# Fourth x tile loaded first, output weights issued in spaced pieces, LayerNorm rows spread by TensorE, and a reordered border, in an eight-core encoder step

**Profiler page.** One profiled execution on the slowest core, in us unless ns is written; L12 is line 12 of the kernel. 1 busy time (PEld: TensorE's weight loads), 2 busy tenths in 40 slices (PEclk: granted clock), 3 DMA queues, 4 the chain that ended last, 5 costly groups with the idle time before them and its releaser, 6 DMA issues.

```text
span 758.5 us, 14588 instructions; the slowest of 8 cores (755.1 to 758.5 us)
## 1 busy us (share of the span) xinstructions
PE 724.9 (96%) x4410; PEld 364.2 (48%) x4410; DVE 383.1 (51%) x943; ACT 276.9 (37%) x612; POOL 439.1 (58%) x554
## 2 busy tenths in 40 slices
PE   5887999999999999999999999999999999999995
PEld 2433455555555545554455554455554445445452
DVE  0376888998899885432221132221122222765756
ACT  1426656665665545252112211112221212433341
POOL 7253688788788887748343433323542223666664
PEclk8999999999999999999999999999999999999998
DMA  9999777789678698633970554100573000111213
GB/s 154 181 241 260 145 145 141 163 181 179 145 173 163 128 115 154 98 67 36 175 117 1 57 73 67 28 1 1 58 108 58 0 1 1 57 56 64 84 57 138
DMA packets 113884, 77.21 MB, mean 102 GB/s; under 512 B 78992, under 2 KB 99024, under 8 KB 113808
## 3 DMA queue, kind: packets, MB, share of 16 engines
q0 software_dynamic: 25776, 27.53, 25.1%
q1 hardware_dynamic: 81984, 32.10, 20.8%
q10 hardware_dynamic: 6048, 16.64, 7.5%
HBM read 71.57 MB, written 9.47 MB: 107 GB/s over the span
## 4 chain that ended last, share of the span: by engine, by line
PE 78%; DMA 12%; DVE 3%; POOL 3%; issue 3%; ACT 1%; DVEq 0%; POOLq 0%; ACTq 0%; SPq 0%
PE pb L892 27%; PE pb L859 27%; PE pb L477 15%; PE pb L728 6%; DMA WA<-w_in 6%; DMA WA<-w_up 3%; DMA x1T<-x1bf 2%; DMA mixT<-mix_tm 1%; PE pb L636 1%; PE pb L678 1%; DVE yacc L1499 1%; POOL WA L1665 1%; DVE ylst L1505 0%; POOL qk_tm L1674 0%; PE pb L869 0%
## 5 line engine op out<-in xcount | busy, mean ns | idle before, releaser
L1887 POOL TENSOR_TENSOR hT<-hr 128x384 bf16<-128x384 bf16 (+2 forms) x160 | 140.5, 881 | 209.2 <-ACT hr L1115 208.5
L859 PE MATMUL pb<-x1T,WA 128*128 128x384 bf16 (+2 forms) x1120 | 201.4, 339 | 3.0 <-DMA x1T<-x1bf 1.6
L1115 ACT ACTIVATE hr<-pb 128x384 bf16<-128x384 f32 (+2 forms) x160 | 82.7, 518 | 283.1 <-PE pb L859 279.4
L477 PE MATMUL pb<-WA,xT 128*128 128x512 bf16 (+1 forms) x768 | 168.4, 366 | 2.6 <-ACT v L1064 1.5
L1499 DVE TENSOR_TENSOR yacc<-yacc,pb 128x512 f32<-128x512 f32 x90 | 61.7, 686 | 193.2 <-PE pb L892 193.1
L859 PEld LDWEIGHTS pb<-x1T,WA 128*128 128x128 bf16 x1120 | 108.5, 98 | 93.6 <-issue 7.4
L892 PE MATMUL pb<-WB,hT 128*128 128x512 bf16 x512 | 113.0, 379 | 0.0
L892 PE MATMUL pb<-WA,hT 128*128 128x512 bf16 x512 | 113.0, 379 | 0.0
L477 PEld LDWEIGHTS pb<-WA,xT 128*128 128x128 bf16 x768 | 71.3, 98 | 73.8 <-issue 9.2
L892 PEld LDWEIGHTS pb<-WA,hT 128*128 128x128 bf16 x512 | 50.1, 98 | 59.7
L892 PEld LDWEIGHTS pb<-WB,hT 128*128 128x128 bf16 x512 | 50.1, 98 | 59.7
(11 more groups left out here) (180 smaller groups left out, 791.9 us busy)
## 6 DMA issues: line engine op xcount, KB each, us to landing
yacc<-xp ACTq DMA_DIRECT2D x16, 512.0 KB, 6.2
y_p<-yacc SPq DMA_DIRECT2D x15, 512.0 KB, 2.7
WA<-w_up POOLq DMA_DIRECT2D x14, 512.0 KB, 11.6
yacc<-xpt ACTq DMA_DIRECT2D x13, 512.0 KB, 5.1
WA<-w_in POOLq DMA_DIRECT2D x4, 1024.0 KB, 33.4
WA<-w_down POOLq DMA_DIRECT2D x8, 512.0 KB, 7.4
WB<-w_down POOLq DMA_DIRECT2D x8, 512.0 KB, 8.2
yacc<-w_out POOLq DMA_DIRECT2D x2, 1024.0 KB, 47.6
```

The source lines that it names most:

```text
L477: ins = pe.matmul(PB[bank_of(s, name)][proj_rows(s, name), 0:c1 - c0], lhsT=x_of(s)[:, kc, 0:R], rhs=w_in_sb(name)[:, kc, :], start=(kc == ...
L859: ins = pe.matmul(PB[up_bank(fc)][:, 0:ncol], lhsT=wup(bi, fc // 2)[:, kc, fc % 2 * 128:fc % 2 * 128 + 128], rhs=x1T[b][:, kc, :], start=( ...
L1115: act.activation(hr[n % 2][:, 0:ncol], PB[up_bank(fc)][:, 0:ncol], AF.Relu).then_inc(a_hr, 1)
L1887: TT(hT[u % 2][:, fc, 0:ncol], hr[n % 2][:, 0:ncol], hr[n % 2][:, 0:ncol], op=ALU.mult).then_inc(g_hT, 1)
```

**Starting point.**

| what | value |
|---|---|
| median of 3 runs | 760.42 us (758.51 to 761.51) |
| profiled execution, its own time | 760.0 us |
| span of the slowest core (core 3) | 758.5 us; the cores 755.1 to 758.5 us |
| PE busy | 724.9 us, 96% of the span |
| DVE, ACT, POOL busy | 51%, 37%, 58% |
| chain that ended last | PE 78%, DMA 12%, DVE 3%, POOL 3% |
| PE busy in 0 to 20, 20 to 40, 40 to 60, 60 to 80, 80 to 100 us | 11.00, 17.88, 16.60, 15.25, 18.80 us |
| PE busy in 280 to 320 us | 38.23 of 40 us |
| DMA share in 20 to 80 us | 1.02 to 1.07; 0.66 in 80 to 100 us |
| DVE TENSOR_TENSOR of 128x512 f32, mean | 686 ns |
| issue to landing of the lnw_b and lnb_b broadcasts (issued at 13.95 and 14.49 us) | 56.1 and 60.0 us |

**Computes.**

```python
def reference_layer(x, ...):
    rq, rk, rv, rg, sq, sk, sv = in_proj(x, pos, w_in)          # 1024 -> 2816, rotary on q and k
    o_ret, s_new = retention(rq, rk, rv, state)                 # 4 heads of 128, decay, chunk-wise state
    mix = concat([silu(rg) * groupnorm(o_ret) * ret_gn_w,
                  sliding_window_softmax(sq, sk, sv, sinks)])   # 8 query heads, 2 kv heads of 64, window 128
    x = layer_norm(ALPHA * x + mix @ w_out, ln1_w, ln1_b)
    h = square(relu(x @ w_up))                                  # 1024 -> 4096
    return layer_norm(ALPHA * x + h @ w_down, ln2_w, ln2_b)
```

**Modification.**

1. The fourth x tile (xpt[2], for s = 3) is issued by ScalarE's queue right after the last input weights have landed, instead of by SyncE behind its other entries.
2. The output weights are no longer issued in one row at the start by GpSimd, but in four pieces: two by ScalarE, two by GpSimd, between computations from v_decay(0) on. ScalarE scales all four parts of the first half in step 2, where it scaled two in step 1 and two in step 2.
3. The LayerNorm weight and bias are loaded as two rows of one partition. VectorE splits the 2048 f32 values into three bf16 parts (four operations), TensorE multiplies a row of ones with them (12 products of 512 columns, K = 1) ahead of the first projection, and ScalarE copies the four banks to lnw_b and lnb_b.
4. The mixed rows of step 0 are transposed by TensorE; the projections sq and skv of step 3 go ahead of the loop.
5. At the border: the last retention scores use bank 2, the output projections, copies, residuals, LayerNorm pieces and GroupNorm product stand in another order, and the first three pieces of w_up are issued at the end of step 14, after one wait for skv of step 16.

```diff
+        ln_row = yacc[0:1, 4:6, :].rearrange("p t d -> p (t d)")
+        ln_rest = yacc[0:1, 2:4, :].rearrange("p t d -> p (t d)")
+        ln_part = [a.bitcast(BF16) for a in (lnw_b[0:1, :], lnb_b[0:1, :], yacc[0:1, 4, :])]
+        LN_BANKS = (2, 5, 6, 7)
...
+        def sc_bank(s):
+            return 2 if s == NS - 1 else B_SC
...
-                if s >= 1:
+                if s == NS - 1:
+                    pe.wait_ge(v_tr, TR["o14"])
+                elif s >= 1:
                     pe.wait_ge(v_S, n_kv(s - 1))
-                if s >= 3:
+                if 3 <= s < NS - 1:
                     pe.wait_ge(v_oadd, 2 * (s - 3) + 2)
                 for h in range(4):
-                    ins = pe.matmul(PB[B_SC][0:R, h * 128:h * 128 + R], lhsT=qkT[p][:, 4 + h, 0:R], rhs=qkT[p][:, h, 0:R],
+                    ins = pe.matmul(PB[sc_bank(s)][0:R, h * 128:h * 128 + R], lhsT=qkT[p][:, 4 + h, 0:R], rhs=qkT[p][:, h, 0:R],
...
+            def mix_first():
+                pe.wait_ge(g_mix, 1)
+                pe.wait_ge(v_rq, 3)
+                transposes(7, mix_tm, 64, 4)
+
+            def ln_rows():
+
+                pe.wait_ge(v_lnp, 4)
+                for c in range(4):
+                    for i in range(3):
+                        ins = pe.matmul(PB[LN_BANKS[c]][:, :], lhsT=WB[0:1, 0:128], rhs=ln_part[i][:, c * 512:(c + 1) * 512],
+                                        start=(i == 0), stop=(i == 2))
+                    ins.then_inc(p_ln, 1)
...
             idle_products(24)
+            ln_rows()
             first_s(0)
+            pe.wait_ge(a_ln, 4)
             idle_products(3)
...
+            proj_sq(3)
             ret_outputs(1)
+            mix_first()
+            proj_skv(3)
...
                 if u == 0 and fcs[0] == 0:
                     pe.wait_ge(v_gate, NS)
-                    pe.wait_ge(v_tr, TR["o14"])
+                    pe.wait_ge(v_mask, NS)
...
-                if nxt:
+                if nxt and s >= 3:
                     proj_sq(s + 1)
                     proj_skv(s + 1)
                 swa_scores(s, 0)
                 if not nxt:
-                    o_last(NS - 3)
                     out_proj(NS - 3, (0,))
-                if nxt:
+                if s == 2:
+                    proj_q(s + 1)
                     swa_values(s - 1)
-                if nxt:
+                elif nxt:
...
+                    swa_values(s - 1)
                     proj_q(s + 1)
                 ret_scores(s)
...
                 if s == NS - 2:
                     sq_last()
-                if nxt:
-                    out_proj(s - 2)
                 if s == NS - 2:
+                    out_proj(s - 2, (0,))
                     P_next_to_last(0)
                     P_next_to_last(1)
+                    out_proj(s - 2, (1,))
+                    o_last(NS - 3)
                     qk_last()
+                elif nxt:
+                    out_proj(s - 2)
             mlp_up(0, range(0, 4))
...
+            def load_w_out(i):
+                act.dma_start(out=yacc[:, 8 + 2 * i:10 + 2 * i, :],
+                              in_=w_out[256 * i:256 * i + 256, :].rearrange("(k p) m -> p k m", p=128)).then_inc(d_wof[i], 16)
...
+            act.wait_ge(p_ln, 4)
+            for c in range(4):
+                act.copy((lnw_b, lnb_b)[c // 2][:, c % 2 * 512:c % 2 * 512 + 512], PB[LN_BANKS[c]][:, :]).then_inc(a_ln, 1)
...
+            act.wait_ge(d_win["vg"][1], 16)
+            act.dma_start(out=yacc[:, 2, :], in_=xpt[2]).then_inc(d_xt[1], 16)
             act.wait_ge(d_ctab, 16)
             v_decay(0)
+            load_w_out(0)
...
+                if s == 2:
+                    scale_w_out(range(0, 2))
                 if s >= 2:
                     exps(s, 0)
-                if s >= 3:
+                if 3 <= s < NS - 1:
                     ln_normalise(s - 3)
                 if s + 2 < NS:
                     x_cast(s + 2)
                 next_loads(s)
-                if s <= 2:
-                    scale_w_out(range(2 * s - 2, 2 * s))
-                if s >= 2:
+                if s == 1:
+                    load_w_out(1)
+                if s == 2:
+                    scale_w_out(range(2, 4))
+                if 2 <= s < NS - 1:
...
+                if fc == 0:
+                    exps(NS - 1, 1)
                 if fc == 1:
                     sink_exp(NS - 1)
-            ln_normalise(NS - 3)
-            x1_cast(BLK[2][0])
+                if fc == 5:
+                    ln_normalise(NS - 4)
             for u in range(1, NU):
                 for fc in range(8):
                     relu(u, fc)
+                    if u == 1 and fc == 1:
+                        ln_normalise(NS - 3)
+                    if u == 1 and fc == 3:
+                        x1_cast(BLK[2][0])
...
+            def ln_split():
+
+                dve.wait_ge(d_ln1, 32)
+                dve.tensor_copy(ln_part[0], ln_row).then_inc(v_lnp, 1)
+                dve.wait_ge(v_lnp, 1)
+                TT(ln_rest, ln_row, ln_part[0], op=ALU.subtract).then_inc(v_lnp, 1)
+                dve.wait_ge(v_lnp, 2)
+                dve.tensor_copy(ln_part[1], ln_rest).then_inc(v_lnp, 1)
+                dve.wait_ge(v_lnp, 3)
+                TT(ln_part[2], ln_rest, ln_part[1], op=ALU.subtract).then_inc(v_lnp, 1)
...
+            ln_split()
             rope_sq(0)
...
-            row_max(1, 1)
...
+            gate(2)
             state_update(1)
             gn_stats(1)
-            gate(2)
             gn_gate(1)
+            mix_first_copy()
...
-                if s == NS - 1:
-                    residual(NS - 4)
                 if nxt:
                     values_normalise(s - 1)
                     rope_sk(s + 1)
                     rope_q(s + 1)
                 ret_mask(s)
+                if not nxt:
+                    residual_adds(NS - 4)
+                    state_update(s)
                 row_max(s, 1)
                 if nxt:
                     rope_k(s + 1)
-                state_update(s)
+                    state_update(s)
                 gn_stats(s)
                 if nxt:
                     gate(s + 1)
                     sq_last_copy()
                     P_next_copy(0)
                     P_next_copy(1)
+                    o_copy(NS - 3)
                     qk_last_copy()
-                    o_copy(NS - 3)
+                elif nxt:
+                    residual(s - 2)
                 else:
-                    residual(s - 2)
+                    residual_stats(NS - 4)
+                    residual_adds(NS - 3)
             values_normalise(NS - 2)
             P_copy(0)
             P_copy(1)
+            residual_stats(NS - 3)
...
+            def load_w_out(g):
+                pool.dma_start(out=Wo[64 * g:64 * g + 64, 4:8, :],
+                               in_=w_out[512 + g * 256:768 + g * 256, :].rearrange("(r d) m -> d r m", d=64)).then_inc(d_wo, 16)
+
             def first_weights(name):
                 pool.wait_ge(p_proj, NGRP * (NS - 1) + GROUPS.index(name) + 1)
                 if name == "skv":
                     load_up(0, 0)
                     load_up(0, 1)
-                elif name == "q":
...
-            for i in range(2):
-                pool.dma_start(out=yacc[:, 8 + 2 * i:10 + 2 * i, :],
-                               in_=w_out[256 * i:256 * i + 256, :].rearrange("(k p) m -> p k m", p=128)).then_inc(d_wof[i], 16)
-            for g in range(2):
-                pool.dma_start(out=Wo[64 * g:64 * g + 64, 4:8, :],
-                               in_=w_out[512 + g * 256:768 + g * 256, :].rearrange("(r d) m -> d r m", d=64)).then_inc(d_wo, 16)
-            pool.dma_start(out=lnw_b[:, :], in_=ln1w.broadcast_to([128, D])).then_inc(d_ln1, 16)
-            pool.dma_start(out=lnb_b[:, :], in_=ln1b.broadcast_to([128, D])).then_inc(d_ln1, 16)
             pool.wait_ge(d_ctab, 16)
...
             state_scale(0)
+            load_w_out(0)
             gn_rstd(0)
             mix(0)
+            load_w_out(1)
             gn_rstd(1)
             mix(1)
...
-                if s == NS - 2:
-                    first_weights("skv")
                 short_sums(s + 1)
                 rope_q(s + 1)
                 if 3 <= s < NS - 2:
                     ln_weight(s - 3)
-                if s == NS - 2:
-                    first_weights("q")
                 rope_k(s + 1)
                 if s == NS - 2:
                     first_weights("k")
                     ln_weight(s - 3)
                 sink_logits(s)
                 gn_rstd(s)
+                if s == NS - 3:
+                    first_weights("skv")
                 if s >= 3:
                     ln_bias(s - 3)
                 mix(s)
             state_scale(NS - 1)
-            ln_rstd(NS - 4)
...
-            square(0, 0)
-            square(0, 1)
-            mix(NS - 1)
-            square(0, 2)
-            ln_rstd(NS - 3)
-            for fc in range(3, 8):
```

(50 more changed lines are left out.)

**Predicted.** The prediction took TensorE to bound the kernel, busy 725 of 758.5 us, so only its idle time could be saved. Its terms +4.5 - 4 - 1.5 = -1 us took 760.4 to 759.4 us, range 752.5 to 765.5 us.

**Effect.** Run time went up by 1.5%.

| | before | after |
|---|---|---|
| median of 4 runs | 760.38 us (758.51 to 761.51) | 771.67 us (769.82 to 772.69) |
| span of the slowest core | 758.5 us (core 3) | 769.4 us (core 2) |
| PE busy | 724.9 us | 725.9 us |

The ratio is 1.0150 (95% interval 1.0125 to 1.0176): the kernel is 11.3 us slower. TensorE's work is nearly the same, so nearly all of the loss is waiting. In some executions the cores of one die run at a lower clock and take longer; every ratio in this document leaves these executions out, while a time in us is the median of all.

The account below looks back on a forecast made before the run.

Parts of the forecast that it names:

- +4.5 us at the start: Kernel start: LayerNorm rows, split and 12 products ahead of the first projection, counted as 4.5 us delay at the last input weights.
- -4 us in 40 to 80 us: After the last input weights: 4 us of TensorE's 8 us idle saved, as the fourth x tile no longer queues.
- -1.5 us at the border: Border, 280 to 320 us: 1.5 us saved of 1.8 us TensorE idle.
- waits for the next weights: Start, behind the delayed first projection: about 1 us of the delay comes back in these waits.
- a warmer clock: Start: perhaps 2 us of the first projection's delay comes back through TensorE's clock.
- two waits seen in the trace before: Behind the fourth x tile, after the input weights: waits of 1.03 and 1.49 us that should go.
- The two small waits counted there: Border: waits of 0.85 and 0.52 us, part of 1.8 us idle in 280 to 320 us.
- The strongest way to the slow side: Step 0's output projection late on top of the whole start delay, 766 us; chance of a slower kernel 0.22.

**Why the prediction was wrong.**

The prediction was 759.4 us, no clear change, with a range of 752.5 to 765.5 us; the kernel took 771.67 us against 760.38 us before (ratio 1.0150). Its sum was +4.5 us at the start, -4 us in 40 to 80 us, nothing behind that, and -1.5 us at the border. On the slowest core the trace has 0.8 us behind at step 0's output projection (the first two terms together), another 6.5 us up to step 12's, 5.0 us at the border, and 1.4 us back in the MLP, 10.9 us in all.

**The main cause** is two waits that the change puts into in-order programs (programs in which a statement waits until all ahead of it are done). First, TensorE's program now waits for the split LayerNorm rows ahead of the first projection: TensorE idles until 18.8 us, 3 us longer than the input weights ask, and then runs 12 products in 5.2 us. With the rows loaded by broadcast DMAs as before, the rest of the change kept, 6.2 us came back (ratio 1.0069 instead of 1.0150). Second, GpSimd's program waits, at the end of step 14, 4.53 us for a projection of step 16, before it issues the first w_up pieces and before it computes what step 15 needs; TensorE then waits 4.29 us at 285 us. With both parts undone the kernel took 761.23 us (ratio 0.9994), so the whole loss is gone. The second wait, with the loads behind it, was worth 5.7 us once the first was undone (ratio 0.9994 instead of 1.0069); 6.2 and 5.7 us make the whole 11.9 us. Undone alone it gave only 2.9 us (ratio 1.0112, 1.0092 to 1.0132, against 1.0125 to 1.0176 for the whole change): the first MLP unit started 6.5 us earlier by the median of the cores, but on the slowest core the MLP units then waited 3.9 us for ScalarE's relu and 2.3 us for a transpose.

**The start delay came out close to its forecast, in part by luck.** Rows landing at about 12.5 us, the split ending near 20 us and the first projection starting near 24 us were the steps; they came at 11, 18.65 and 24.0 us. The 12 products were put at 4 us, from the pace of the first projection before, and took 5.2 us; the split ended early by about as much. The split's two subtractions took 2.29 and 2.28 us for 2048 values. The Trainium skill, "VectorE: DVE Perf Modes", section "The TRN2 errata — SBUF-src ops pay a fixed extra latency per instruction", gives 2291 ns as measured for a float32 addition of two tensors of 2048 values, and the trace agrees. Of the 8.3 us at the first projection 1 us was to come back in waits for the next weights and 2 us from a warmer clock, which leaves 5.3 us and not the 4.5 us that were counted; the trace has 5.5 us. The waits for further input weights did go (1.3 us before, none after). The 2 us from the clock are shown by no run: the first 16 products of the projections took 4.7 us (granted clock 0.60) instead of 5.1 us (0.54). Keeping the LayerNorm work and moving it behind the first projection gave 5.2 us back (ratio 1.0082), which shows that the place was most of the cost.

**The gain in 55 to 80 us was forecast well in its size.** It was put at 4 us, of which 2.5 us were two waits seen in the trace before and the rest a guess. The slowest core is 5.5 us behind at 53 to 58 us and 0.8 us behind at step 0's output projection, so 4.7 us were gained; by the median of the cores it is 4.0 us. With the two bad parts undone that projection starts at 75.6 us, against 78.9 us in the kernel before. Both waits are gone. Whether the earlier x tile, the later output weights or the missing broadcasts brought the gain was not run apart.

**The step that failed is the border,** taken as -1.5 us. The two small waits counted there (0.85 and 0.52 us) did go, but the stretch from step 12's output projection to the first MLP unit grew from 27.6 to 32.6 us. The prediction looked only at what the new order removes and gave the moved wait no term. In the diff the loads stand behind a wait for the skv projection of step 16, moved one step up and ahead of the LayerNorm bias and the GroupNorm product. In the trace before, GpSimd computed in 261.2 to 266.8 us, while that projection ended at 264.7 us; nobody waited for it. Moved to 261.2 us the same wait would have been about 3.5 us long (an estimate from these two times). In the kernel after, GpSimd is free at 268.05 us and the projection ends at about 272 us. Ahead of the rotary sums stand the same 7 us of work as before, and 2.8 us of issue instead of 1.9 us. The wait and the added load could be read from the trace before and the diff.

**A second step failed in size: what comes after 80 us.** The sum took the state at 80 us as carried unchanged. Between step 0's and step 12's output projection the slowest core lost 6.5 us more (0.8 to 7.3 us behind). By the median of the eight cores it is 2.9 us (1.8 to 4.7 us behind), so the slowest core lost more than most. One wait is on every core: TensorE waits 1.5 to 3.0 us for the transposed q and k of step 3, which no core did before. The others differ: on the slowest core 1.6 us for a transpose of P and 3.2 us in three waits of the same products, which the profile puts down to ScalarE's copies of the values; four cores have none of 0.5 us or more. The spans went from 755.1 to 758.5 us before to 763.3 to 769.4 us after. With the two bad parts undone the wait for q and k stays on all eight cores (1.2 to 3.7 us): of 3.3 us gained at step 0's output projection 1.5 us are left at step 12's. SyncE's order of transposes in step 3 looked like the reason. With that order put back alone the kernel took 769.35 us (ratio 1.0121, an interval that overlaps the whole change's): the wait for q and k shrank to 0.4 us or less on all cores, and six cores had one of 1.4 to 2.3 us for the transposed P, where three had one before this edit. With it put back on top of the two other parts the kernel took 761.90 us instead of 761.23 us, and the wait moved to the transposed keys. What holds these transposes up is open.

**The good parts end at nothing.** With the two bad parts undone the first MLP unit starts 3.5 us earlier than in the kernel before, but the first down unit only 0.9 us, and the time is the same in the end. The sum credited its gains of 4 and 1.5 us in full, but at a ratio of 0.9994 (0.9971 to 1.0018) at most some 2 us of them can be left. The slowest core waits 4.0 us for ScalarE's relu and 2.9 us for a transpose of normalised rows; the kernel before had 1.5 and 1.6 us. The relu's wait is longer on all eight cores (2.3 to 4.6 us instead of 1.5 to 2.2 us), the transpose's stands on two cores only. The border's new order of those engines was not run apart, so that it causes these waits is argued, not shown.

The strongest way to the slow side named in the prediction, a late output projection, was the wrong one: step 0's output projection waited 0.23 us only, and that for VectorE. The 766 us given for that way were not added up from terms.

**What to carry to other kernels.**

When a wait moves up in an in-order program, ask what then stands behind it: read the time at which the engine reaches the new place, the time at which the awaited work ends, and add all that the program owes after it. Work for later that is put ahead of the first critical operation costs its whole chain (load, split, products), not just its own busy time: 6.2 us here, against about 1 us for the same work behind it, which is within the noise. A wait removed in one stage can give nothing in the end: look for the next wait behind it.

**What the runs showed of the hardware.**

TensorE's granted clock was 0.50 (1.2 GHz) during the LayerNorm products, after 7.9 us idle, and they started 0.42 us apart; behind the first projection, at a granted clock of 0.92 (2.4 GHz for most of the time), the same products started 0.22 us apart. The Trainium skill, "TensorE: Matmul & The Clock Gate", section "Wait — 56ns, not 53.3ns?", gives 426.7 and 215.7 ns from start to start for 512 columns at the two clocks (1.2 and 2.4 GHz), and both runs agree. The lower clock was there at the border too: after 4.29 us idle four products of 512 columns took 1.91 us at this clock,

```profile
285.20:290.00 4.80, 4.74 (x21) 2.57 (x22) 3.76 (x16) 0.00 (x0) 4.72 (x5) 0.50 1.31 145
```

against 1.02 to 1.03 us for the same four elsewhere. From the transposes to the first MLP unit it took 13.2 us there, and 10.9 us with the w_up loads issued at their old place and no wait, so this wait cost some 2 us more than its own length.

Two loads of 4 KB to one partition, issued at 2.93 and 3.31 us, landed at about 11 us, some 8 us later, behind larger loads of SyncE's queue.
